# Attention in pairs of head groups: alternating halves of the array, results out of one bank

### Which function is being tuned?

```python
# A: sliding window, 16 query heads on 4 key heads, head size 64, with a sink in the denominator
scores = einsum('bnqhgd,bnkhd->bnhgqk', qc, kb) * HEAD_DIM ** -0.5
m = maximum(max(scores), sink)
p = exp(scores - m)
out = einsum(p / (sum(p) + exp(sink - m)), vb)
# B: 8 heads of size 64 over own + previous chunks, with a position bias
scores = einsum('bnqhd,bnkhd->bnqkh', qc, kb) * HEAD_DIM ** -0.5 + bias
out = einsum('bnqkh,bnkhd->bnqhd', softmax(scores), vb)
# M: 4 heads of size 128 over 256 memory tokens
out = einsum('bhsm,bmhd->bshd', softmax(einsum('bshd,bmhd->bhsm', q, mk) * M_HEAD_DIM ** -0.5), mv)
```

### Which lines change?

On TensorE two neighbouring groups are now a pair, and their score products alternate: head by head, first the one group's, then the other's, which lie in different halves of the array's rows (A, B). Value products alternate in the same way, in different halves of the columns, and both groups of a pair write one result bank: the one into partitions 0 to 63, the other into 64 to 127. `y_copy` takes the whole bank at once, so that there is one copy and one subtraction for a pair. The order on TensorE becomes score(pair), value(pair-3), turn(pair-2). The buffers of probabilities and small statistics grow from 4 to 6; the score banks stay at 4. M groups share a result bank but their products do not alternate.

```diff
@@ -718,7 +718,10 @@
     scale_of = {"A": HD ** -0.5, "B": 1.0, "M": P ** -0.5}
     first_b = [next(n for n, g in enumerate(groups) if g[0] == "B" and g[1] == t) for t in range(NT)]
     N = len(groups)
-    RING = 4
+
+
+    PAIRS = N // 2
+    BANKS, RING = 4, 6
     with ExitStack() as ctx:
         def sb(name, shape):
             return ctx.enter_context(nc.sbuf_tensor(f"{name}{layer}", shape, F32))
@@ -736,7 +739,7 @@
         total = sb("total", [P, RING, 4])
         inv = sb("inv", [P, RING, 4])
         sink_l = sb("sink_l", [P, AQ])
-        S = banks[0:RING]
+        S = banks[0:BANKS]
         PT = banks[4:6]
         Y = banks[6:8]
         bias_in = [layer_sem(f"bias_in{s}") for s in range(2)]
@@ -765,29 +768,34 @@
 
             @block.tensor
             def _(pe):
-                def score(n):
+                def score_one(n, j):
+
                     kind, t, g = groups[n]
-                    if n >= RING:
-                        pe.wait_ge(expd, n - RING + 1)
-                    bank = bank3(S[n % RING], kind, t)
+                    bank = bank3(S[n % BANKS], kind, t)
+                    o = (g % 2) * HD
                     if kind == "A":
-                        o = (g % 2) * HD
-                        for j in range(4):
-                            for half in range(2):
-                                q0 = t * P + half * CHUNK
-                                k0 = max(0, q0 - CHUNK)
-                                mm = pe.matmul(bank[half * CHUNK:(half + 1) * CHUNK, j, :],
-                                               projT[o:o + HD, QA_T + (g // 2) * 4 + j, q0:q0 + CHUNK],
-                                               projT[o:o + HD, KA_T + g // 2, k0:k0 + P], start=True, stop=True)
-                    elif kind == "B":
-                        o = (g % 2) * HD
-                        mm = pe.matmul(bank[:, 0, :], projT[o:o + HD, QB_T + g // 2, t * P:(t + 1) * P],
-                                       projT[o:o + HD, KB_T + g // 2, 0:(t + 1) * P], start=True, stop=True)
-                    else:
-                        for j in range(2):
-                            mm = pe.matmul(bank[:, j, :], projT[:, QM_T + g + j, t * P:(t + 1) * P],
-                                           mkT[:, g + j, :], start=True, stop=True)
-                    mm.then_inc(scored, 1)
+                        for half in range(2):
+                            q0 = t * P + half * CHUNK
+                            k0 = max(0, q0 - CHUNK)
+                            mm = pe.matmul(bank[half * CHUNK:(half + 1) * CHUNK, j, :],
+                                           projT[o:o + HD, QA_T + (g // 2) * 4 + j, q0:q0 + CHUNK],
+                                           projT[o:o + HD, KA_T + g // 2, k0:k0 + P], start=True, stop=True)
+                        return mm
+                    if kind == "B":
+                        return pe.matmul(bank[:, 0, :], projT[o:o + HD, QB_T + g // 2, t * P:(t + 1) * P],
+                                         projT[o:o + HD, KB_T + g // 2, 0:(t + 1) * P], start=True, stop=True)
+                    return pe.matmul(bank[:, j, :], projT[:, QM_T + g + j, t * P:(t + 1) * P],
+                                     mkT[:, g + j, :], start=True, stop=True)
+
+                def score(pair):
+                    kind, t, _ = groups[2 * pair]
+                    if 2 * pair >= BANKS:
+                        pe.wait_ge(expd, 2 * pair + 2 - BANKS)
+                    for j in range(heads_in[kind]):
+                        for n in (2 * pair, 2 * pair + 1):
+                            mm = score_one(n, j)
+                            if j == heads_in[kind] - 1:
+                                mm.then_inc(scored, 1)
 
                 def turn(n):
                     kind, t, g = groups[n]
@@ -799,41 +807,45 @@
                         mm = pe.transpose(PT[n % 2][:, b * P:(b + 1) * P], probs[:, n % RING, b * P:(b + 1) * P], ident[:, :])
                     mm.then_inc(turned, 1)
 
-                def value(n):
-                    kind, t, g = groups[n]
-                    pe.wait_ge(turned_out, n + 1)
-                    if n >= 2:
-                        pe.wait_ge(y_out, n - 1)
-                    y = Y[n % 2]
-                    pt = probsT[:, n % 2, :]
+                def value(pair):
+                    kind, t, _ = groups[2 * pair]
+                    pe.wait_ge(turned_out, 2 * pair + 2)
+                    if pair >= 2:
+                        pe.wait_ge(y_out, pair - 1)
+                    y = Y[pair % 2]
                     if kind == "A":
-                        o = (g % 2) * HD
                         for j in range(4):
                             for half in range(2):
                                 v = va_mid[:, t - 1] if half == 0 and t > 0 else va[:, t]
                                 q = j * P + half * CHUNK
-                                mm = pe.matmul(y[o:o + HD, q:q + CHUNK], v[:, g * HD:(g + 1) * HD],
-                                               pt[:, q:q + CHUNK], start=True, stop=True)
+                                for n in (2 * pair, 2 * pair + 1):
+                                    g = groups[n][2]
+                                    mm = pe.matmul(y[(n % 2) * HD:(n % 2 + 1) * HD, q:q + CHUNK], v[:, g * HD:(g + 1) * HD],
+                                                   probsT[:, n % 2, q:q + CHUNK], start=True, stop=True)
                     elif kind == "B":
-                        o = (g % 2) * HD
                         for b in range(t + 1):
-                            mm = pe.matmul(y[o:o + HD, 0:P], vb[:, b, g * HD:(g + 1) * HD], pt[:, b * P:(b + 1) * P],
-                                           start=(b == 0), stop=(b == t))
+                            for n in (2 * pair, 2 * pair + 1):
+                                g = groups[n][2]
+                                mm = pe.matmul(y[(n % 2) * HD:(n % 2 + 1) * HD, 0:P], vb[:, b, g * HD:(g + 1) * HD],
+                                               probsT[:, n % 2, b * P:(b + 1) * P], start=(b == 0), stop=(b == t))
                     else:
-                        for j in range(2):
-                            for b in range(MEM // P):
-                                mm = pe.matmul(y[:, j * P:(j + 1) * P], mv[:, b, (g + j) * P:(g + j + 1) * P],
-                                               pt[:, j * MEM + b * P:j * MEM + (b + 1) * P],
-                                               start=(b == 0), stop=(b == MEM // P - 1))
+                        for n in (2 * pair, 2 * pair + 1):
+                            g = groups[n][2]
+                            for j in range(2):
+                                for b in range(MEM // P):
+                                    mm = pe.matmul(y[:, (g + j) * P:(g + j + 1) * P], mv[:, b, (g + j) * P:(g + j + 1) * P],
+                                                   probsT[:, n % 2, j * MEM + b * P:j * MEM + (b + 1) * P],
+                                                   start=(b == 0), stop=(b == MEM // P - 1))
                     mm.then_inc(y_full, 1)
 
-                for i in range(N + RING):
-                    if i < N:
-                        score(i)
-                    if RING - 1 <= i < N + RING - 1:
-                        turn(i - RING + 1)
-                    if i >= RING:
-                        value(i - RING)
+                for pair in range(PAIRS + 3):
+                    if pair < PAIRS:
+                        score(pair)
+                    if pair >= 3:
+                        value(pair - 3)
+                    if 2 <= pair < PAIRS + 2:
+                        turn(2 * (pair - 2))
+                        turn(2 * (pair - 2) + 1)
 
             @block.vector
             def _(dve):
@@ -853,7 +865,7 @@
                     if n >= RING:
                         dve.wait_ge(turned, n - RING + 1)
                     dve.wait_ge(scored, n + 1)
-                    bank = bank3(S[s], kind, t)
+                    bank = bank3(S[n % BANKS], kind, t)
                     if kind == "A":
                         if t == 0:
                             step(nc.vector.memset(bank[0:CHUNK, :, CHUNK:P], LOW))
@@ -870,9 +882,10 @@
                             dve.wait_ge(bias_in[t % 2], 16 * (t // 2 + 1))
 
                             step(nc.vector.memset(bias[t % 2][0:CHUNK, :, W - CHUNK:W], LOW))
-                        step(nc.vector.scalar_tensor_tensor(S[s][:, 0:W], S[s][:, 0:W], HD ** -0.5,
+                        scores = S[n % BANKS][:, 0:W]
+                        step(nc.vector.scalar_tensor_tensor(scores, scores, HD ** -0.5,
                                                             bias[t % 2][:, g, 0:W], ALU.mult, ALU.add))
-                        nc.vector.tensor_reduce(neg_m[:, s, 0:1], S[s][:, 0:W], AX_X, ALU.max,
+                        nc.vector.tensor_reduce(neg_m[:, s, 0:1], scores, AX_X, ALU.max,
```

(55 more changed lines are left out.)

### What does the profiler show before the change?

The page is one execution under the profiler, slowest core; times in us unless marked ns, Lnnn a source line. Parts: engine busy times, 40 slices in busy tenths (PEclk is TensorE's granted clock), DMA queues, the critical chain, the costliest instruction groups (busy, mean ns, idle before and its releaser), DMA issues. The chain is left out here.

```text
span 4079.9 us, 37783 instructions
## 1 busy us (share of the span) xinstructions
PE 3454.6 (85%) x11368; PEld 1935.9 (47%) x11368; DVE 2521.3 (62%) x6616; ACT 849.3 (21%) x2383; POOL 1710.4 (42%) x1326
## 2 busy tenths in 40 slices
PE   6999999899877777777779899989997778787776
PEld 4776787444433333333348768864443333333332
DVE  3317332777777777787631563256778777777774
ACT  1225322111111111111112443211111111111111
POOL 0333343444444544444424234444444444544452
PEclk8999999999989989999989999989999998999998
DMA  8221222899999999999922202249999999999996
GB/s 204 87 78 37 78 93 100 330 406 408 421 421 422 421 413 421 415 407 421 421 102 93 68 30 95 93 189 395 407 415 421 421 421 416 422 417 419 408 418 289
DMA packets 193476, 1218.16 MB, mean 299 GB/s; under 512 B 20496, under 2 KB 26656, under 8 KB 61344
## 3 DMA queue, kind: packets, MB, share of 16 engines
q0 software_dynamic: 147456, 1073.81, 63.8%
q1 hardware_dynamic: 45856, 142.42, 10.9%
HBM read 1206.71 MB, written 9.44 MB: 298 GB/s over the span
## 5 line engine op out<-in xcount | busy, mean ns | idle before, releaser
L1234 POOL DMA_INDIRECT uv_ring<-uv_tab,idx_all x1024 | 1218.9, 1190 | 1413.0 <-PE psum L1520 1307.2
L1350 DVE CUSTOM_DVE_ANT_0 uv_ring<-uv_ring,x 128x1024 f32<-128x1024 f32 x1024 | 1235.1, 1223 | 581.7 <-DMA uv_ring<-uv_tab,idx_all 580.9
L1519 PE MATMUL psum<-uv_ring,diag 128*128 128x512 f32 x2048 | 1144.4, 642 | 459.0 <-ACT diag L1481 458.9
L1520 PE MATMUL psum<-uv_ring,diag 128*128 128x512 f32 x2048 | 1108.7, 624 | 0.0
L1519 PEld LDWEIGHTS psum<-uv_ring,diag 128*128 128x128 f32 x2048 | 395.6, 203 | 1034.8 <-ACT diag L1481 627.9
L1520 PEld LDWEIGHTS psum<-uv_ring,diag 128*128 128x128 f32 x2048 | 413.4, 202 | 537.0 <-issue 537.0
L1481 ACT ACTIVATE diag<-ident,weight 128x128 f32<-128x128 f32 x1024 | 340.9, 392 | 509.1 <-PE psum L1520 255.5
L1473 ACT ACTIVATE th<-z_in 128x4 f32<-128x4 f32 x256 | 52.2, 204 | 1550.0 <-DVE z_in L1355 1550.0
L537 POOL TENSOR_TENSOR w_lo<-raw_mw,w_hi 128x1024 fp32r<-128x1024 f32 x96 | 229.7, 2392 | 319.9 <-POOLq L536 319.9
L1499 PE MATMUL psum<-xT,wq 128*128 128x512 f32 (+2 forms) x576 | 250.6, 554 | 13.6 <-DMA wq<-w_q 10.3
L537 POOL TENSOR_TENSOR y_lo<-raw_w,y_hi 128x1024 fp32r<-128x1024 f32 x56 | 136.3, 2435 | 250.7 <-POOLq L536 250.7
(11 more groups left out here) (210 smaller groups left out, 3831.5 us busy)
## 6 DMA issues: line engine op xcount, KB each, us to landing
raw_mw<-w_merge SPq DMA_DIRECT2D x96, 512.0 KB, 3.4
raw_w<-w_proj SPq DMA_DIRECT2D x56, 512.0 KB, 3.4
wq<-w_q SPq DMA_DIRECT2D x36, 576.0 KB, 8.0
uv_ring<-uv_tab,idx_all POOLq DMA_INDIRECT x1024, 16.9
wm<-w_mem SPq DMA_DIRECT2D x4, 2048.0 KB, 21.5
bias_rows<-ext_sb SPq DMA_DIRECT2D x1, 5120.0 KB, 54.5
bias_odd<-bias_rows SPq DMA_DIRECT2D x2, 2048.0 KB, 8.1
bias_even<-bias_rows SPq DMA_DIRECT2D x2, 1536.0 KB, 6.9
```

The lines of the kernel that those rows point to most:

```text
L1234: nc.gpsimd.indirect_dma_start(ring[:, slot, :], None, uv_rows, bass.IndirectOffsetOnAxis(ap=idx_all[:, unit, k:k + 1], axis=0)).then_inc( ...
L1350: done = mark(nc.vector.tensor_tensor_reduce(u, u, tokens, 1.0, 0.0, ALU.mult, ALU.add, z[:, g % 2, k:k + 1]))
L1519: pe.matmul(acc(tile, 0), d, v[:, 0:512], start=False, stop=last)
L1520: pe.matmul(acc(tile, 1), d, v[:, 512:1024], start=False, stop=last).then_inc(row_free, 1)
```

### How fast was the old version?

| | us |
|---|---|
| median of three runs | 4093.04 (4088.2 to 4094.86) |
| the profiled execution | 4081.67 |
| its span | 4079.9 |
| PE busy in the span | 3454.6 (85%) |
| DVE busy in the span | 2521.3 (62%) |
| attention of the first layer: first score product starts | 282.23 |
| attention of the first layer: last copy of transposed probabilities starts | 426.4 |

### What was expected?

Only attention changes, about 145 us in each of two layers, with VectorE the limit afterwards. Savings of 11, 6.5 and 8 us, put at 25 a layer, less 5: 20, 40 in all; 4093 - 40 = 4053 us (4032 to 4073).

### Did it help?

Change in run time: -1.7%.

| | us |
|---|---|
| kernel after, median of four runs | 4019.62 (4017.52 to 4022.22) |
| kernel before, median of four runs beside it | 4090.62 (4084.96 to 4094.86) |
| ratio after to before | 0.9828, 95% interval 0.9813 to 0.9844 |
| profiled execution after, and its span | 4020.96, 4019.2 |
| attention, from its first score product to the first transpose of the next stage: before | 147.3 and 147.2 (two layers) |

The kernel became 71 us faster, and attention took 69.9 us less over the two layers. The two profiled executions differ by less, 60.7 us, because the rest of the kernel took 9.2 us more in the one after (4.0 of it in the retrieval and projections between the two attentions, 1843.4 us before and 1847.4 after); thirteen executions of the kernel before, run beside the last two experiments, lie between 4080.20 and 4100.44 us.

What follows compares the result with a forecast made beforehand.

Steps and rivals of the forecast that it cites:

- TensorE is the limit in the late part: Late part of attention, before the change: TensorE busy 16.38 of 17 us, VectorE 14.39.
- Alternating products in different halves run in half the time: Value products, perhaps scores, on TensorE: about half the time; a B group at t=3 needs 1.3 to 1.7 us.
- VectorE loses half of its copies, about 20 us a layer, and limits afterwards: VectorE's result copies: 10.9 us a layer saved for A, about 9.1 for B; VectorE then limits.
- A groups save 11 us a layer, by the copies: A groups on VectorE: each falls from about 2.9 to 2.2 us, saving 11 us over 16 groups.
- B groups at t=3 save 6.5 us: B groups at t=3: about 1.9 us each on VectorE against 2.70 us, saving 6.5 us over 8 groups.
- B groups at smaller t: B groups before t=3, said to be already nearer to VectorE's limit: 8 us saved together.
- M groups next to nothing: M groups in attention: they gain almost nothing.
- 5 us a layer taken off for the coarser steps of pairs: Attention's pipeline: coarser steps, PSUM waits in twos, filling and draining a pair deeper; 5 us taken off the gain.

Runs made afterwards that it cites:

- the last two experiments: The kernel before with one result copy for two groups, 4087.88 us; the kernel after without alternation, each pair's second score moved behind values, 4112.46 us.

### Why was the prediction wrong?

The main cause of the 71 us is that TensorE, which set the pace in most of attention and not only in its late part, got by with far less time: busy 131.4 us of the 147.3 of the first layer before, 83.6 of 112.3 after. Three quarters of that fall (to 96.2 us) come from the order in pairs alone, in which two groups' products of one kind stand side by side, and one quarter from alternating them. VectorE then became the limit, so that the halved result copies (VectorE busy 109.6 us before, 89.0 after) counted too. The table has the sum of both layers' attention, with parts of the change taken alone and together. The order in pairs includes the six buffers, the longer lags and the result bank that two groups share. (Busy time goes by the profile's modelled ends of products, in the same way for every row.)

| us | attention | TensorE busy | VectorE busy | kernel |
|---|---|---|---|---|
| before | 294.5 | 262.6 | 219.2 | 4090.6 |
| single groups, six buffers and the longer lags | 283.9 | 255.9 | 221.3 | 4072.7 |
| one result copy for two groups, all else as before | 291.8 | 262.0 | 177.3 | 4087.9 |
| order in pairs alone | 264.8 | 195.0 | 222.4 | 4055.7 |
| order in pairs, alternation | 258.3 | 174.6 | 221.9 | 4047.1 |
| order in pairs, one copy for a pair | 239.1 | 192.5 | 179.1 | 4032.6 |
| all three (after) | 224.6 | 167.4 | 178.1 | 4019.6 |

Halving the copies changed nothing while TensorE was the limit, and took 25.7 us off attention once the order in pairs had shortened TensorE's work. The granted clock is no cause: its mean over the first layer's attention was 0.94 before and 0.95 after.

The next table cuts the first layer by kind of group: A (sliding window), B (own and previous chunks, by tile t) and M (memory). A stretch goes from the start of GpSimd's product for its first group to that for the first group of the next kind; the M groups of the last tile, with the drain, are not in it. Where the lags are longer TensorE works on later groups' scores and earlier groups' values in the same stretch, so that a part of a difference can belong to the neighbouring kind.

| first layer, us | A | B, t=0 to 2 | B, t=3 | M, t=0 to 2 |
|---|---|---|---|---|
| before | 43.5 | 55.0 | 20.1 | 15.4 |
| longer lags, single groups | 34.4 | 62.2 | 20.0 | 13.2 |
| order in pairs alone | 34.4 | 49.6 | 17.7 | 12.3 |
| and one copy for a pair | 35.4 | 41.2 | 14.4 | 10.5 |
| and alternation (after) | 33.7 | 37.8 | 14.0 | 10.4 |

- **TensorE is the limit in the late part** (16.38 of 17 us busy): right. A pipeline loop through VectorE, GpSimd and TensorE was as long as two groups' work there (5.68 us at t=3), but with the lags lengthened and the waits for GpSimd gone, the B groups at t=3 still took 20.0 us. With the two groups of a pair side by side they took 17.7, and VectorE was 96% busy.
- **Alternating products in different halves run in half the time**: right, and for row halves too (B's values 25.5 to 12.3 us busy). What the prediction missed is that groups side by side get most of it without alternation: B's values fell to 15.2 us, the scores of two B groups at t=3 took 1.13 us together, and even the transposes fell from 33.6 to 27.2 us. Without the alternation the kernel took 4032.6 us, so it is worth 13 us of 71.
- **VectorE loses half of its copies, about 20 us a layer, and limits afterwards**: right, in the B groups from t=1 on (92 to 94% busy) and in M's (88 to 94%). With two copies for a pair again, the kernel took 4047.1 us, 27 us more. The same saving put into the kernel before changed nothing (4087.9 us, ratio 0.9984 to 1.0004).
- **A groups save 11 us a layer, by the copies**: the size was nearly right (9.8 us), the reason is not borne out, which is luck. The longer lags, with or without pairs, already show 9.1 us of it (part of which may be shifted into B's stretches), and one copy for a pair took nothing off them.
- **B groups at t=3 save 6.5 us**: right, 6.1 us.
- **B groups at smaller t, "already nearer to VectorE's limit", save 8 us, M groups next to nothing**: this step failed. They measured 17.3 us, and 5.0 us over three of the four tiles. VectorE was no nearer to its limit there: 79, 72 and 81% busy at t=0, 1 and 2, against 80% at t=3, while TensorE was 88, 93 and 96% busy. So these groups too had TensorE's time to gain. Its clock shows the same: with the same work, the B groups at t=1 took 19.8 us in the first layer, at a granted clock of 0.83 in the mean (0.50, which is 1.2 GHz, from 337 us for 6.8 us, after TensorE had been busy 9.06 of 10), and 16.9 us in the second, at 1.00 (2.4 GHz).
- **5 us a layer taken off for the coarser steps of pairs**: somewhat too much. Filling and draining became dearer by 3.2 us (outside the stretches above a layer spent 13.2 us before and 16.4 after); no run shows a further cost of the steps.

The sum, per layer: forecast 25 less 5, 20 us. Measured: 9.8 + 17.3 + 6.1 + 5.0 = 38.2, less 3.2 for fill and drain, 35.0 us. Of the 15 us between them, 9.3 are B's at smaller t and 5.0 are M's.

The longer lags have a share of their own: single groups with them, without pairs, took 4072.7 us, and their attention 8.4 us less in the second layer; in the first it was 2.2 us less, with TensorE's clock at 0.50 (1.2 GHz) for 24 us. How the gain of the order in pairs splits between the lags and the groups side by side stays open beyond that, as pairs with the short lags were not run. With the second score of each pair moved behind the values of an earlier pair, on top of the run without alternation, the kernel took 4112.5 us, slower than before, and TensorE was busy 132.9 us in the first layer instead of 96.2; part of that is the clock, 0.81 in the mean instead of 0.96. What limits the A groups after the change stays open as well: in their stretches neither TensorE (up to 86%) nor VectorE (up to 88%) was full.

### What carries over to other kernels?

When two engines are both close to full, relieving the second one gives nothing until the first is relieved, so price each half of such a change behind the other. Here half of VectorE's copies were worth nothing within the interval before, and 27 us afterwards. A wait seen in the profile is not yet a cost: the weight loads waited 29.3 us in a layer for GpSimd, but removing that wait alone gained 8.4 us at most. Compare the busy time of the limiting engine between runs, and not only its instructions' durations: instructions of one kind that stand side by side can take less of the engine's time together than apart. Results that share a bank, one per half of the partitions, make one evacuation of two, at the price of one (691 against 688 ns).

### What was not expected of the hardware?

Products in different halves of the array overlapped without any alternation by hand: two B groups' scores of 512 columns each, simply one after the other in different halves of the rows, took 1.13 us together, as long as one group's took alone (1.12 us). Values overlapped in part: eight products in one half of the columns and then eight in the other took 1.55 us, alternated 1.09, and eight alone 1.09. A's score products, in 64 rows by 64 columns, overlapped already in two halves before (16 took 1.09 us), and in all four quarters they went from 15.7 to 8.6 us of busy time for 256 instructions.
